# Selected blocks of the sample group: chosen beside the prompt's compression, gathered memory to memory during prompt attention, and attended for both key groups at once

**Trace summary.** How to read it: one execution, slowest core, us unless ns; L and a number is a source line. 1 busy time by engine, 2 the same in 40 slices (tenths; PEclk the granted TensorE clock), 3 DMA queues, 4 the chain that set the end, 5 groups by cost and what they waited for, 6 DMA issues and landing times. The chain is left out here.

```text
span 3386.9 us, 47576 instructions
## 1 busy us (share of the span) xinstructions
PE 2854.4 (84%) x17265; PEld 2461.1 (73%) x17265; DVE 1446.8 (43%) x3034; ACT 1125.7 (33%) x1980; POOL 592.3 (17%) x994
## 2 busy tenths in 40 slices
PE   3799979999749864695888697999885999999996
PEld 3677657877639644694666247888775999999995
DVE  2455545665441366113666321111324444444446
ACT  2576656776342122112565101111113111111112
POOL 5466553663000100000211330000000000000000
PEclk9899989999869875797999757999997999999998
DMA  9688885886241241523000535111232111111101
GB/s 115 98 122 119 115 120 70 124 128 90 82 156 44 77 149 33 164 89 100 14 14 1 173 114 163 38 43 31 88 113 74 38 37 52 53 44 37 50 25 50
DMA packets 276179, 275.06 MB, mean 81 GB/s; under 512 B 53002, under 2 KB 233470, under 8 KB 275496
## 3 DMA queue, kind: packets, MB, share of 16 engines
q1 hardware_dynamic: 216222, 183.08, 20.0%
q0 software_dynamic: 39680, 58.12, 11.6%
q10 hardware_dynamic: 20106, 31.69, 4.8%
HBM read 239.88 MB, written 36.71 MB: 82 GB/s over the span
## 5 line engine op out<-in xcount | busy, mean ns | idle before, releaser
L232 POOL DMA_DIRECT2D raw<-in_cache_nsa_kv x768 | 457.0, 595 | 352.4 <-issue 311.3
L2344 PE MATMUL bank<-u2H,fwiH 128*128 128x344 f32 x1056 | 338.2, 320 | 38.6 <-DVE fwiL L2711 38.6
L405 ACT ACTIVATE cy<-bank 64x512 f32<-64x512 f32 x512 | 303.5, 593 | 123.2 <-PE bank L286 116.1
L2344 PE MATMUL bank<-u2H,fwiL 128*128 128x344 f32 x1056 | 337.8, 320 | 0.0
L2344 PE MATMUL bank<-u2L,fwiH 128*128 128x344 f32 x1056 | 337.6, 320 | 0.0
L2344 PE MATMUL bank<-cxH,cwH 128*128 128x512 f32 x768 | 324.9, 423 | 2.8 <-DVE cxL L517 2.8
L2344 PE MATMUL bank<-cxL,cwH 128*128 128x512 f32 x768 | 307.0, 400 | 0.0
L2344 PE MATMUL bank<-cxH,cwL 128*128 128x512 f32 x768 | 306.9, 400 | 0.0
L2344 PEld LDWEIGHTS bank<-u2H,fwiH 128*128 128x128 f32 x1056 | 199.4, 189 | 39.1 <-issue 39.1
L2344 PEld LDWEIGHTS bank<-u2H,fwiL 128*128 128x128 f32 x1056 | 199.1, 189 | 0.0
L2344 PEld LDWEIGHTS bank<-u2L,fwiH 128*128 128x128 f32 x1056 | 198.8, 188 | 0.0
(11 more groups left out here) (484 smaller groups left out, 5885.8 us busy)
## 6 DMA issues: line engine op xcount, KB each, us to landing
raw<-in_cache_nsa_kv POOLq DMA_DIRECT2D x768, 64.0 KB
fwi<-in_w_ffn_in SPq DMA_DIRECT2D x44, 512.0 KB, 3.8
raw<-in_cache_nsa_kv SPq DMA_DIRECT2D x256, 64.0 KB
wada<-in_w_ada ACTq DMA_DIRECT2D x8, 2048.0 KB
fwo<-in_w_ffn_out SPq DMA_DIRECT2D x22, 512.0 KB
gwg<-in_w_in SPq DMA_DIRECT2D x20, 512.0 KB, 3.9
mwada<-in_w_ada SPq DMA_DIRECT2D x4, 2048.0 KB, 8.9
mwada<-in_w_ada_final SPq DMA_DIRECT2D x4, 2048.0 KB, 7.9
```

The costliest lines, as they stand in the source:

```text
L232: eng.dma_start(raw[8 * q:8 * q + 8, t % 2, nt], pages[bass.ds(at[n], 1), :, :, P * kv:P * kv + P] .rearrange("o n s c -> (o n) s c")).the ...
L405: ins = act.activation(y[HD * odd:HD * odd + HD, kk % 3, 0:2, g, 0:HP], k.bank[6 + odd][HD * g:HD * g + HD, :].rearrange("p (i r) -> p r i ...
L2344: mm = pe.matmul(out, a[x], b[y], start=start and n == 0, stop=stop and n == 2)
```

**Old kernel.**

- median of 3 runs: 3384.51 us (3382.14 to 3388.45)
- profiled execution, its own time: 3388.5 us
- its span: 3386.9 us
- mean granted TensorE clock: 0.905 of full
- PE / DVE / ACT / POOL busy, share of the span: 84% / 43% / 33% / 17%

**Computes.**

```python
DEC_BATCH = 8; PAST_LEN = 8192; PAGE_SIZE = 128; NSA_KV_HEADS = 2; NSA_HPG = 4; HEAD_DIM = 64
SEL_BLOCK = 64; SEL_TOPN = 16; WINDOW = 512
# nsa_core(q, ..., kc, vc, cend, ks_blk, vs_blk, kw, vw, ...)
s_c = jnp.einsum('btghd,bngd->btghn', qg, kc) + bias_c
p_c = masked_softmax(s_c, (dist_c >= 0)[:, None, None, :])
o_c = jnp.einsum('btghn,bngd->btghd', p_c, vc)
imp = jnp.einsum('btgn,nj->btgj', jnp.sum(p_c, axis=3), block_cover(n_c, n_sel))
score = jnp.where(valid, jnp.where(forced, BIG, imp), NEG)     # forced: blocks 0, cur - 1, cur
_, idx = lax.top_k(score, min(SEL_TOPN, n_sel))
k_sel = ks_blk[bi, gi, idx].reshape(b, tq, NSA_KV_HEADS, -1, HEAD_DIM)
v_sel = vs_blk[bi, gi, idx].reshape(b, tq, NSA_KV_HEADS, -1, HEAD_DIM)
s_s = jnp.einsum('btghd,btgkd->btghk', qg, k_sel) + bias_s
o_s = jnp.einsum('btghk,btgkd->btghd', masked_softmax(s_s, ...), v_sel)
s_w = jnp.einsum('btghd,bsgd->btghs', qg, kw) + bias_w         # window of 512
o_w = jnp.einsum('btghs,bsgd->btghd', masked_softmax(s_w, ...), vw)
return gates[..., 0:1] * o_c + gates[..., 1:2] * o_s + gates[..., 2:3] * o_w
```

**Patch.**

`prompt_compress` now also does the samples' compressed scores, their softmax, the choice of blocks and the addresses (`k.tix`, in SBUF), and stores the gated probabilities in DRAM (`dP_d`). Its loads are reordered: the prompt's pieces first, all four at once into separate buffers, then the page table, then the weights; the samples' compressed keys go on ScalarE's queue. `prompt_attention` gets, at the end of each of the 32 units of GpSimd's loop, a `gather(u)`: eight (or seven) register-addressed transfers from the cache in DRAM to a buffer `dsel_d` in DRAM, each of 64 tokens of one group, keys and values (128 pieces of 256 bytes). `decode_attention` loads the window, then for each sample the gathered tokens of both groups from `dsel_d`, 1 MB each into buffers of their own; turns and scores both groups in one matmul over 128 rows; copies half of the turned keys with VectorE and half with ScalarE; and takes the value products for both groups at once, 128 weight columns with 8 moving columns.

```diff
 # prompt_compress
         @block.sync
-            load_cmp_weights(k, sp, w1, w2, perow, (s_w1, s_w2, s_pe))
             for kv in range(2):
-                if kv:
-                    sp.wait_ge(s_tr, 2)
                 for g in range(G):
-                    sp.dma_start(turned[:, g], src[:, :, kv, g, :]).then_inc(s_raw, 16)
+                    sp.dma_start(turned[:, kv, g], src[:, :, kv, g, :]).then_inc(s_raw, 16)
+            for g in range(G):
+                sp.dma_start(pti[g:BG:G, :], k.i["page_table"]).then_inc(s_pt, 16)
+            for kv in range(2):
+                sp.dma_start(w1[:, kv]...).then_inc(s_w1[kv], 16)
...
+            sp.wait_ge(s_scl, 1)
+            sp.dma_start(k.dP_d, S[:, :]).then_inc(s_st, 16)
         @block.tensor
+            for b in range(B):
+                if b % 2 == 0:
+                    pe.wait_ge(s_kc[b // 2], 16)
+                mm = pe.matmul(k.bank[4][0:64, :], qp[:, 64 * b:64 * b + 64], kcT[:, b, :], start=(b == 0), stop=(b == B - 1))
...
+            pe.matmul(k.bank[2][0:BG, :], gsel[:, :], S[:, :], start=True, stop=True).then_inc(s_imp, 1)
...
+            hidden(0, 0)
+            hidden(0, 1)
+            pe.wait_ge(s_w1[1], 16)
+            hidden(1, 0)
+            pe.wait_ge(s_ix, 1)
+            pe.matmul(k.bank[3][:, 0:BG * TOPN], k.ones[0:BG, :], tbd[:, :, :]...).then_inc(s_tbb, 1)
+            hidden(1, 1)
         @block.vector
+            # the choice, instruction by instruction as in decode_attention before
...
+            dve.tensor_copy(k.tix[:, :], k.bank[3][0:1, 0:BG * TOPN]).then_inc(s_idx, 1)
 # prompt_attention
         @block.gpsimd
+            def gather(u):
+                b, g, n0 = u // 4, u // 2 % 2, 8 * (u % 2)
+                at = nc.values_load_multi_w_load_instructions(
+                    k.tix[0:1, 8 * u:8 * u + 8], engines=(mybir.EngineType.Pool,), ...)[1]
+                for n in range(n0, min(n0 + 8, TOPN - 1)):
+                    pool.dma_start(k.dsel_d[SEL * (n % 2):SEL * (n % 2) + SEL, b, n // 2, :, g, :],
+                                   tokens[bass.ds(at[n - n0], SEL), 2:4, g, :]).then_inc(k.s_gath[b], 16)
             for u in range(NU):
                 if u + 1 < NU:
                     factors(u + 1)
                 if u:
                     combine(u - 1)
+                gather(u)
             combine(NU - 1)
 # decode_attention
         @block.sync
-            # (loads of kcT, page table, gates, biases; then for each of the 16 pairs:)
-                for n in range(8):
-                    sp.dma_start(kvs[64 * (n % 2):64 * (n % 2) + 64, r, n // 2, :], tokens[bass.ds(at[n], SEL), 256:512]).then_inc(s_blk[r], 16)
+            for b in range(B):
+                sp.dma_start(win[:, b], k.o["win_sample"][0, b].rearrange("(c p) v g d -> p c (v g d)", p=P)).then_inc(s_win[b], 16)
+            sp.wait_ge(s_z, 1)
+            for b in range(B):
+                sp.wait_ge(k.s_gath[b], 16 * G * (TOPN - 1))
+                sp.dma_start(kvs[0:SEL, b], k.dsel_d[0:SEL, b].rearrange("p m v g d -> p m (v g d)")).then_inc(s_kv[b], 16)
+                sp.dma_start(kvs[SEL:P, b, 0:7], k.dsel_d[SEL:P, b, 0:7].rearrange("p m v g d -> p m (v g d)")).then_inc(s_kv[b], 16)
+                sp.dma_start(kvs[SEL:SEL + 1, b, 7, :], new[b:b + 1, 256:512]).then_inc(s_kv[b], 16)
+                if b == 1:
+                    sp.dma_start(vc[:, :, :, :], k.vc_d).then_inc(s_vc, 16)
         @block.gpsimd
-                for m in range(4, 8):
-                    pool.indirect_dma_start(out=kvs[0:n, r, m, :], ..., in_offset=...gidx[0:n, bg, m:m + 1]...).then_inc(s_ga[r], 16)
         @block.scalar
-                act.activation(vsel[:, bg], kvs[:, r, :, P + HD * g:P + HD * g + HD], ACT.Copy).then_inc(s_vs, 1)
+                act.activation(sT[:, b % 2, 512:1024], k.bank[turn_banks(b)[1]][:, :], ACT.Copy).then_inc(s_sTa, 1)
         @block.vector
-                    dve.tensor_copy(sT[half, bg % 2, 512 * a:512 * a + 512], k.bank[2 + a][half, :]).then_inc(s_sTs, 1)
+                dve.tensor_copy(sT[:, b % 2, 0:512], k.bank[turn_banks(b)[0]][:, :]).then_inc(s_sTd, 1)
         @block.tensor
-            def sel_scores(bg):
-                    mm = pe.matmul(k.bank[5 + a][0:64, :], qp[half, 64 * b:64 * b + 64], sT[half, bg % 2, 512 * a:512 * a + 512],
+            def sel_scores(b):
+                    mm = pe.matmul(k.bank[5 + a][0:64, :], qp[:, 64 * b:64 * b + 64], sT[:, b % 2, 512 * a:512 * a + 512],
             def values(b, sel):
-                        mm = pe.matmul(k.bank[1 if sel else 4][HD * g:HD * g + HD, 4 * b:4 * b + 4], v,
-                                       pT[:, 8 * sel + n, 8 * b + 4 * g:8 * b + 4 * g + 4], start=(n == 0), stop=(n == 7))
+                    mm = pe.matmul(k.bank[4 if sel else 1][:, 8 * b:8 * b + 8], v, pT[:, 8 * sel + n, 8 * b:8 * b + 8],
+                                   start=(n == 0), stop=(n == 7))
```

More of the change, by code:

```diff
@@ L1511, in prompt_compress @@
     NPP = T // STRIDE
-    s_raw, s_w1, s_w2, s_pe = k.sem("s_pr_raw"), k.sem("s_pr_w1"), k.sem("s_pr_w2"), k.sem("s_pr_pe")
+    BG = B * G
+    NEAR = PAST // SEL - 13
+    s_raw, s_w1, s_w2 = k.sem("s_pr_raw"), [k.sem(f"s_pr_w1{kv}") for kv in range(2)], k.sem("s_pr_w2")
     s_tr, s_xt, s_hid, s_gelu, s_out, s_outs, s_zero = (k.sem(f"s_pr_{x}") for x in ("tr", "xt", "hid", "gelu", "o", "os", "z"))
+    s_q0, s_qp, s_pt, s_gt, s_st, s_sig = (k.sem(f"s_ds_{x}") for x in ("q0", "qp", "pt", "gt", "st", "sig"))
+    s_const, s_sc, s_ch, s_nm, s_exp, s_p, s_imp = (k.sem(f"s_ds_{x}") for x in ("const", "sc", "ch", "nm", "exp", "p", "imp"))
+    s_rows, s_tb, s_ix, s_tbb, s_idx, s_scl = (k.sem(f"s_ds_{x}") for x in ("rows", "tb", "ix", "tbb", "idx", "scl"))
+    s_kc = [k.sem(f"s_ds_kc{j}") for j in range(4)]
     with ExitStack() as ctx:
@@ L1516, in prompt_compress @@
         w2 = k.sb("pw2", [P, 2, 2, HD], ctx=ctx)
-        perow = k.sb("pperow", [32, P], ctx=ctx)
-        turned = k.sb("pturned", [NPP, G, STRIDE, HD], ctx=ctx)
+        turned = k.sb("pturned", [NPP, 2, G, STRIDE, HD], ctx=ctx)
         xt = k.sb("pxt", [P, 2, 8, G, NPP], ctx=ctx)
         hid = k.sb("phid", [P, 2, 2, G, NPP], ctx=ctx)
+        kcT = k.sb("kcT", [P, B, NPIECE], ctx=ctx)
+        qp = k.sb("sqpad", [P, 8 * 72], ctx=ctx)
+        mx = k.sb("dsmx", [64, 1], ctx=ctx)
+        nm = k.sb("dsnm", [64, 1], ctx=ctx)
+        ls = k.sb("dsls", [64, 1], ctx=ctx)
+        gsel = k.sb("gsel", [64, BG], ctx=ctx)
+        iti = k.sb("diti", [P, P], I32, ctx=ctx)
+        iota = k.sb("diota", [BG, P], ctx=ctx)
+        pti = k.sb("dpti", [BG, NPAGES], I32, ctx=ctx)
+        tokb = k.sb("dtokb", [BG, NPAGES, 2], ctx=ctx)
+        imp = k.sb("dimp", [BG, P], ctx=ctx)
+        imp2 = k.sb("dimp2", [BG, P], ctx=ctx)
+        v8 = k.sb("dv8", [BG, TOPN], ctx=ctx)
+        ix = k.sb("dix", [BG, TOPN], U32, ctx=ctx)
+        tb = k.sb("dtb", [BG, TOPN], ctx=ctx)
+        hit = k.sb("dhit", [BG, 2, P], ctx=ctx)
+        tbd = k.sb("dtbd", [BG, BG, TOPN], ctx=ctx)
+        S = k.sb("dsS", [64, NPIECE], ctx=ctx)
+        ixf, gt = k.dixf, k.dgt
         block = ctx.enter_context(nc.Block())
@@ L1547, in _, with hidden @@
                         mm = pe.transpose(k.bank[f][:, NPP * (2 * q + g):NPP * (2 * q + g) + NPP],
-                                          turned[:, g, s2:s2 + 2, :].rearrange("p s d -> p (s d)"), k.ident[0:NPP, 0:NPP])
+                                          turned[:, kv, g, s2:s2 + 2, :].rearrange("p s d -> p (s d)"), k.ident[0:NPP, 0:NPP])
                 mm.then_inc(s_tr, 1)
-            pe.wait_ge(s_w1, 32)
-            pe.wait_ge(s_w2, 32)
[L1552 to L1558, removed]
+            pe.wait_ge(s_xt, 4)
+            pe.wait_ge(s_const, 4)
+            pe.wait_ge(s_p, 1)
+            pe.matmul(k.bank[2][0:BG, :], gsel[:, :], S[:, :], start=True, stop=True).then_inc(s_imp, 1)
+            def hidden(kv, c):
+                for j in range(16):
+                    mm = pe.matmul(k.bank[4 + 2 * kv + c][:, 0:2 * NCP], w1[:, kv, j // 8, j % 8, P * c:P * c + P],
+                                   xt[:, kv, j % 8, :, j // 8:j // 8 + NCP], start=(j == 0), stop=(j == 15))
+                mm.then_inc(s_hid, 1)
+            pe.wait_ge(s_nm, 1)
+            pe.wait_ge(s_w1[0], 16)
+            hidden(0, 0)
[3 more added lines that the diff above has]
+            pe.wait_ge(s_ix, 1)
+            pe.matmul(k.bank[3][:, 0:BG * TOPN], k.ones[0:BG, :], tbd[:, :, :].rearrange("p n m -> p (n m)"),
+                      start=True, stop=True).then_inc(s_tbb, 1)
+            hidden(1, 1)
+            pe.wait_ge(s_w2, 32)
             for kv in range(2):
@@ L1572, in _, with pieces @@
         def _(dve):
-            for f in range(4):
+            ch = Chain(dve, s_ch)
+            dve.wait_ge(s_q0, 1)
+            for g in range(G):
+                half = slice(HD * g, HD * g + HD)
```

(127 more changed lines are left out.)

288 lines of the change are left out of this document (119 added, 169 removed).

**Effect.** New time over old: 0.9845, so faster.

The kernel after the change takes 3322.57 us (median of 4 runs, 3316.01 to 3348.34); the kernel before took 3383.32 us in the runs it is compared with (3370.89 to 3388.45). The ratio is 0.9845, 95% interval 0.9813 to 0.9878: it is faster by about 61 us (1.55%). The time lies in the forecast range, 6.6 us above the forecast. The profiled spans are 3386.9 and 3322.9 us, 64.0 us apart.

The account below looks back on a forecast made before the run. Three stages in a row, each closed by a barrier, add their lengths; TensorE, mostly at granted clock 0.5, bounds the samples' attention behind its serial chain. Sum: 3384.5 - 84 + 6 + 10 = 3316 us, range 3288 to 3352 us.

Parts of the forecast that it names:

- the samples' attention: Stage of 182 us, forecast at some 98 us, so 84 us less.
- the compression stage: Takes over the choice; loads of 2 MB more and the chain should cost 6 us, mostly hidden by its TensorE work.
- One turn and one score for both groups: Samples' attention: selected scores (53.5 us) and turning (27.9 us) both halve, about 41 us less; 55 us for eight samples.
- The choice out of the stage: Samples' attention: a serial chain of the first 42 us or so, before the window's first key is turned, leaves the stage.
- the turning of the window's keys: Samples' attention: the window now starts at the barrier, is paced by its loads and takes 20 us.
- the prediction had 190: Prompt attention: GpSimd issues 240 transfers in 155 us, about 190 us with register reads, against 221 us of waiting.
- The term that was most off: Samples' attention: half as many value matmuls load twice the columns, similar length; last softmax and values 20 to 25 us.
- Prompt attention: Gathers fit except in short units; with the last gather ahead of the final add, 10 us more.
- The strongest way to slower: Prompt attention: GpSimd's issue takes twice as long beside busy VectorE, 400 instead of 293 us, about 3415 us; slower 0.05.

**Why the prediction was right, and which of its terms were not.**

The prediction said 3316 us, 68 us less than the median before, and the kernel took 3322.6 us, 61 less. The main cause of that gain is the samples' attention, 182.7 us before and 114.4 us after (the "turns" are transpositions of keys on TensorE; "selected" keys are those of the chosen blocks). That the sum came so close is in part luck: this stage gained 68.4 us and not 84, and the compression stage, 4.2 us shorter where 6 us more were forecast, made up for 10 of the missing 16.

Within the samples' attention two things made the gain, and each was put back alone:

- **One turn and one score for both groups.** The part from the first selected turn to the last selected score took 103.0 us before and 52.1 after. With turns and scores taken per group again, and gathers and loads left as they are after the change, it took 101.1 us. The prediction named this term (about 41 us less TensorE work, 55 us for this part) and was right in kind; turns and scores together fell from 81.4 to 30.7 us, by more than half, because the granted clock rose as well, from 0.57 to 0.84.
- **The choice out of the stage.** The head, up to the first selected turn, took 58.0 us before and 26.6 after. With the choice done once more in the stage, the head was 27.6 us longer, which is most of these 31.4, and the stage 23.2 us. The prediction had it right that this chain stood ahead of the rest. It made the head 20 us long, and it was 26.6: the step that failed took the turning of the window's keys to start at the barrier and to be paced by their loads. It starts 11.7 us behind the barrier, since it waits for GpSimd, which now issues nine transfers (4.6 us) before it clears the padded queries, and for VectorE and TensorE, which first spread the block numbers. From there it took 14.9 us, and TensorE waited for none of the window's loads.

Both rest on a third: the data must be there in time. With the 240 gathers issued inside the stage it took 235.5 us and the kernel 3435.9 us, slower than before the change. In prompt attention GpSimd had the time: its waiting on VectorE there fell from 221.1 to 63.4 us, while the 32 units took 271.5 us instead of 270.9. The gathers cost it 169 us there (141 us of issue, 28 us idle just before, where it reads the addresses); the prediction had 190.

**The term that was most off: the value products.** The prediction held that half as many matmuls with twice the weight columns take a similar time, and put the tail, from the last selected score to the end of the stage, at 20 to 25 us. The tail took 34.7 us, 20.8 before. The last batch of value products took 27.5 us for 128 records of 128 weight columns, against 13.8 us for 256 records of 64, both at a granted clock near 0.5. With the narrow form put back alone the batch took 13.8 us again, the stage 90.7 us instead of 113.4, and the kernel 3304.7 us (0.9757 of the kernel before, interval 0.9732 to 0.9781). So this part of the change is a loss of 23 us of stage inside a gain of 61. At 4 or 8 moving columns such a matmul is all weight load: loads are under way in 27.4 of the 27.5 us, and in 13.7 of 13.8. In the wide form one record starts every 213 ns. In the narrow form two start together, 7 ns apart, and the next two 107 ns later. So the step that failed is not that twice the columns load twice as long, which they did (107 and 213 ns at the granted clock 0.5); it left out that the narrow form's loads ran two at a time. (That the two of a pair are those of the two groups is inferred; 64-column records that all write the same partitions start one by one.) A tile of 128 tokens takes two records in the wide form and two pairs in the narrow one: 0.43 against 0.21 us.

The Trainium skill, "TensorE: Matmul & The Clock Gate", section "LDWEIGHTS (loading the stationary operand)", says that a weight load takes its number of columns divided by 1.2, in ns, which makes 107 ns for 128 columns. Where the granted clock was 1.0, the wide records of the trace after start 112 ns apart (median), close to it; at the granted clock 0.5 they start 213 ns apart, twice as far, and the measurement decides. The same page, section "Why this matters for your kernels", says that matmuls whose outputs go to distinct column groups of the array run at the same time; the narrow form, whose two groups write PSUM partitions 0 to 63 and 64 to 127, is such a pair, and its records, which start 7 ns apart, agree.

**The compression went the other way.** The prediction said 6 us more; the stage got 4.2 us shorter, with the choice in it. The step that failed: it added the choice's cost to a stage of unchanged order and left out what the new order of the loads gives. Turning and hidden layers wait for the prompt's pieces, which stood behind 4 MB of weights. With the weights ahead of them again the stage took 55.6 us instead of 43.6, and TensorE sat idle for 13.2 us until the pieces landed. So the order gave 12 us back, and without it the stage, with the choice in it, was 7.7 us longer than before the change, close to the 6 us of the prediction. The choice's 12 us of small VectorE steps run beside the hidden layers' 17 us on TensorE.

**Prompt attention was right in size, by luck: most of its 10.5 us came from elsewhere.** The prediction put 10 us on it, for short units in which GpSimd would fall behind, and for the last gather ahead of the last add. It got 10.5 us longer. The units lost 0.6 us, the last add 2.5 us, and 7.4 us is a drain: the DRAIN instruction with which GpSimd closes the stage takes 7413 ns in the kernel after, 43 ns before. It was 34 ns with the gathers taken out of the stage, and 7413 ns still when the last of them had been issued 14 us ahead of the last add, so it isn't a wait for them to land; they land 2.0 us after issue (median). This cost the prediction did not have at all.

**The strongest way to slower did not come.** It was that GpSimd's issue takes twice as long beside a busy VectorE. Eight transfers took 4.7 us there, against the 5.2 us of eight transfers early in the kernel before, from which the prediction reckoned.

**What to carry to other kernels.**

Small serial chains (a choice, a softmax over few rows, addresses) belong beside a stage that another engine bounds, and transfers whose issue is dear belong on an engine that waits there; check for each stage what was put in, down to the last units, because two portions of gathers in one unit, four times over, cost about 10 us where one in each cost under 1. What a merge of matmuls gives depends on the side that it joins. The scores joined contraction rows (64 records of 64 rows became 32 of 128 rows, with the same 64 weight columns and 512 moving ones), and that halved them. The value products joined weight columns where only 8 columns move: each load took twice as long, and two loads that had run side by side became one. Look at the records times the time between their starts, not at the number of matmuls. What the wide form does with a long moving side no run here shows. When a stage gets new loads, put first what the longest chain waits for.

**What the runs showed of the hardware.**

- The DRAIN by which GpSimd closes a block in which it issued register-addressed or plain transfers of its own queue took 7413 ns behind the 240 transfers of prompt attention in six different kernels, to the nanosecond, and 43 and 34 ns at the close of the same stage in the two kernels without them. Behind nine transfers, in the samples' attention after, it took 5551 ns, hidden since the other engines work on:

```profile
L2088 POOLq DRAIN  x1: 5551/5551/5551, 1879.2 to 1879.2; - x1
```

  With all 240 gathers and nine other transfers in one stage it took 8037 ns. What it does in that time no run here shows; it was as long with the last transfer landed 13 us before.
- With 8 moving columns or fewer, records with 128 fp32 weight columns started 213 ns apart at the granted clock 0.5 and 112 ns apart at 1.0. Records with 64 columns, whose outputs went in turn to PSUM partitions 0 to 63 and 64 to 127, started in pairs, 107 ns from pair to pair at 0.5, before the change and again with the narrow form put back.
- The granted clock moved with the work taken out: in the selected part it was 0.84 with half of the turns and scores, 0.62 with all of them put back (0.57 before), and 0.92 with the value products in the narrow form. So part of what a removal gives came through the clock, and none of these terms is strictly a sum. No run changes the clock alone.
